# The block inversion and ten low parts move from GpSimd to VectorE

### What is the reference?

```python
hn = rmsnorm(x, norm1[l])
proj = hn @ w_in[l]
xr, yr, qkv_raw, z, rest = jnp.split(proj, SPLITS[:4], axis=-1)
...
xc, rc_new = causal_conv(xr, rg_conv_s[l], rg_conv_w[l])
...
qkv, gc_new = causal_conv(qkv_raw, gdn_conv_s[l], gdn_conv_w[l])
...
kkt = jnp.einsum("bhnid,bhnjd->bhnij", kb, k) * decay
A = jnp.eye(C, dtype=k.dtype) + jnp.where(strict, kkt, 0.0)
rhs = jnp.concatenate([v * beta[..., None], kb * jnp.exp(gc)[..., None]], axis=-1)
sol = lax.linalg.triangular_solve(A, rhs, left_side=True, lower=True, unit_diagonal=True)
...
x = x + jnp.concatenate([out_rg, out_gdn], axis=-1) @ w_out[l]
hf = rmsnorm(x, norm2[l])
x = x + (jax.nn.silu(hf @ w_gate[l]) * (hf @ w_up[l])) @ w_down[l]
...
y = rmsnorm(x, final_norm)
```

### What does the change do?

VectorE computes the low parts of units 2 to 11, at places between its evacuations, and all columns in every elimination step of the 32 by 32 blocks. The low part of unit 1 and the inversion of the samples' 8 by 8 blocks stay on GpSimd.

```diff
@@ -48,7 +48,6 @@
 WQ = P + HIST + HIST + LS
 BL = 32
 NB = P // BL
-SPLIT = 6
 
 
 BIG = [("k", 0), ("k", 1), ("x", 0), ("k", 2), ("k", 3), ("x", 1), ("v", 0), ("x", 2), ("v", 1), ("v", 2),
@@ -169,7 +168,7 @@
     es, us, ts = (A(n, [LS, H, LS]) for n in ("es", "us", "ts"))
     acomp8, xt8 = A("acomp8", [H, LS, LS]), A("xt8", [H, LS, LS])
     junk = A("junk", [P, H, P])
-    xtmp_low = junk[:, :, :].rearrange("p h m -> p (h m)")
+    xtmp = junk[:, :, :].rearrange("p h m -> p (h m)")
     rg_w = A("rg_w", [P, R, 2, P])
     h_own = A("h_own", [P, R, NO])
     rs_b = A("rs_b", [P, T])
@@ -190,7 +189,6 @@
     solve_at = A.at
     eg = [A(f"eg{s}", [P, H, P]) for s in range(2)]
     acomp, xt = A("acomp", [P, BL, BL]), A("xt", [P, BL, BL])
-    xtmp = A("xtmp", [P, max(SPLIT, 8) * (BL - max(SPLIT, 8))])
     ht_at = A.at
     ht = A("ht", [P, 2, KT, T], F32R)
 
@@ -258,8 +256,8 @@
     tap0, conv, silu_done = S("tap0_done"), S("conv_done"), S("silu_done")
     gr_done, d_mm, e_exp, ktr, sqk, small, ksc, gram, u_done = (
         S(n) for n in ("gr_done", "d_mm", "e_exp", "k_stat_tr", "sqk", "kscale_step", "kscale_done", "gram", "u_done"))
-    a_out, a_in, a8_in, sol, sol_low, sol8 = (
-        S(n) for n in ("a_out", "a_in", "a8_in", "sol", "sol_low", "sol8"))
+    a_out, a_in, a8_in, sol, sol8 = (
+        S(n) for n in ("a_out", "a_in", "a8_in", "sol", "sol8"))
     d_out, ts_in, d_turn = (S(n) for n in ("d_out", "ts_in", "d_turn"))
     d_ld = [S(f"d_ld{n}") for n in range(2)]
     gate_mm, rg_tanh, rg_t, rg_sq, rg_vec, rg_fin = (
@@ -299,7 +297,7 @@
     turned_at = {t: n for n, t in enumerate((1, 2, 3, 4, 5, 0, 6, 7, 8))}
     solved_at = {t: n for n, t in enumerate((1, 2, 3, 4, 5, 0, 6, 7, 8))}
     carried_at = {t: n for n, t in enumerate((1, 2, 3, 4, 5, 6, 7, 0, 8))}
-    SOL, SOL_LOW, SOL8 = 2 + 2 * (BL - 1), 2 * (BL - 1 - SPLIT), 2 + 2 * (LS - 1)
+    SOL, SOL8 = 2 + 2 * (BL - 1), 2 + 2 * (LS - 1)
     SCAN = 8
     EARLY = 4
     OUT_BANKS = [4, 5, 0, 1, 6, 4, 5, 6]
@@ -509,7 +507,6 @@
                 load_w(u)
 
             eng.wait_ge(sol, SOL)
-            eng.wait_ge(sol_low, SOL_LOW)
             eng.dma_start(scratch["d"].rearrange("c h b j i -> (c h b) j i"), xt[:, :, :]).then_inc(d_out, 16)
             eng.wait_ge(d_out, 16)
             for n, cs in enumerate(D_PARTS):
@@ -1308,9 +1305,9 @@
         def _(eng):
             def split(u):
 
-                if way(u) == 0:
+                if way(u) != 1:
                     low_part(eng, u)
-                elif way(u) == 1:
+                else:
                     w_raw, w_hi, _ = raw_part(eng, u)
                     eng.tensor_copy(w_hi, w_raw).then_inc(hi_done[way(u)], 1)
 
@@ -1362,7 +1359,7 @@
 
             def eliminations(first, last):
                 for j in range(first, last):
-                    eliminate(eng, xt, acomp, xtmp, 0, min(j + 1, SPLIT), j, sol, 2 + 2 * j)
+                    eliminate(eng, xt, acomp, xtmp, 0, j + 1, j, sol, 2 + 2 * j)
 
             def recur(j, *steps):
 
@@ -1396,7 +1393,9 @@
             eng.wait_ge(rs_done, 3)
             evacuate(0)
             evacuate(1)
+            split(2)
             convolve(0)
+            split(3)
             eng.wait_ge(gate_proj, 4)
             eng.wait_ge(graw_zero, 1)
             eng.tensor_tensor(graw[:, 0:NC, :], psum[:, 6, 0:NC * 2 * H].rearrange("p (c k) -> p c k", k=2 * H),
@@ -1407,9 +1406,11 @@
             eng.wait_ge(g_step, 1)
             eng.reciprocal(sp[:, 3, :], sp[:, 3, :]).then_inc(g_step, 1)
             for u in (2, 3, 4):
+                split(u + 2)
                 evacuate(u)
                 convolve(u)
             recur(0, *range(SCAN))
+            split(7)
             weigh(0)
 
             evacuate(5)
@@ -1418,12 +1419,14 @@
             weigh(2)
             weigh(3)
 
+            split(8)
             evacuate(6)
             weigh(4)
             weigh(5)
             convolve(6)
             weigh(6)
 
+            split(9)
             evacuate(7)
             recur(1, 0, 1, 2)
             weigh(7)
@@ -1431,11 +1434,13 @@
             convolve(7)
             weigh(8)
 
+            split(10)
             evacuate(8)
             convolve(8)
             eng.wait_ge(a_in, 16)
             eliminations(0, 10)
 
+            split(11)
             evacuate(9)
             recur(2, *range(SCAN))
             eliminations(10, BL - 1)
@@ -1733,8 +1738,6 @@
             eng.wait_ge(more_in, NMORE)
             history(0)
             history(1)
-            split(2)
-            split(3)
             count = [0]
 
             def keep_state(u):
@@ -1826,33 +1829,26 @@
                 eng.wait_ge(sem, 1)
                 eng.memset(x[:, :, :].rearrange("p j i -> p (j i)")[:, 0:n * n:n + 1], 1.0).then_inc(sem, 1)
 
-            split(4)
             keep_state(2)
             decay_rows(0)
             decay_rows(1)
-            split(5)
             rows_beside(4)
-            split(6)
             rows_beside(5)
-            split(7)
             finish_rg(0)
             prepare(0)
             rows_beside(6)
             prepare(1)
-            split(8)
             prepare(2)
             prepare(3)
             rows_beside(7)
             prepare(4)
             prepare(5)
             prepare(6)
-            split(9)
             rows_beside(8)
             prepare(7)
             prepare(8)
             unit(xt, BL, sol)
             finish_rg(1)
-            split(10)
 
             n = slice(0, NC)
             for n, cs in ((P, slice(0, NC)), (LS, slice(NC, MT))):
@@ -1869,14 +1865,7 @@
 
             rows_beside(9)
 
-            eng.wait_ge(a_in, 16)
-            eng.wait_ge(sol, 2)
-            for j in range(SPLIT, BL - 1):
-                eliminate(eng, xt, acomp, xtmp_low, SPLIT, j + 1, j, sol_low, 2 * (j - SPLIT))
-                if j == SPLIT + 2:
-                    split(11)
-                if j == 22:
-                    rows_beside(10)
+            rows_beside(10)
             finish_rg(2)
             history(10)
             keep_state(10)
@@ -1914,7 +1903,7 @@
                     unit(xt8, LS, sol8)
                     eng.wait_ge(a8_in, 16)
                     for j in range(LS - 1):
-                        eliminate(eng, xt8, acomp8, xtmp_low, 0, j + 1, j, sol8, 2 + 2 * j)
+                        eliminate(eng, xt8, acomp8, xtmp, 0, j + 1, j, sol8, 2 + 2 * j)
                 if t == 7:
                     finish_rg(3)
                     eng.wait_ge(rg_fin, 4 * R)
```

### What did one profiled run look like?

How to read it: one execution, slowest core, us unless ns; L and a number is a source line. 1 busy time by engine, 2 the same in 40 slices (tenths; PEclk the granted TensorE clock), 3 DMA queues, 4 the chain that set the end, 5 groups by cost and what they waited for, 6 DMA issues and landing times.

```text
span 472.6 us, 7974 instructions; the slowest of 8 cores (464.1 to 472.6 us)
## 1 busy us (share of the span) xinstructions
PE 428.5 (91%) x3142; PEld 401.5 (85%) x3142; DVE 233.8 (49%) x442; ACT 157.5 (33%) x330; POOL 158.6 (34%) x268
## 2 busy tenths in 40 slices
PE   0996899999899877996998999989999999999993
PEld 0994599798788776996997888979999999999993
DVE  2340275338744778999859778966121121110002
ACT  3364364396335723522403264203320000021110
POOL 0463468524763587894133522412000000000000
PEclk9999599999999997999899999979999999999998
DMA  7978201110120212223590295059998888810001
GB/s 193 279 226 273 103 1 46 44 46 26 31 56 7 58 50 90 91 90 105 112 336 4 70 300 217 1 182 332 302 325 308 285 287 282 287 43 1 1 1 47
DMA packets 30132, 65.45 MB, mean 138 GB/s; under 512 B 12552, under 2 KB 14600, under 8 KB 30096
## 3 DMA queue, kind: packets, MB, share of 16 engines
q1 hardware_dynamic: 30096, 64.95, 42.6%
HBM read 62.76 MB, written 2.19 MB: 137 GB/s over the span
## 4 chain that ended last, share of the span: by engine, by line
PE 59%; DVE 15%; DMA 8%; ACT 6%; issue 6%; POOL 5%; POOLq 0%; DVEq 0%; SPq 0%; ACTq 0%
PE psum L957 17%; PE psum L974 9%; PE psum L727 5%; DMA xs<-in_x_t 5%; DMA xin<-in_x 3%; DVE xt L434 3%; PE psum L134 3%; PE psum L864 3%; PE psum L136 3%; PE psum L135 3%; DVE xtmp L431 2%; PE psum L773 2%; PE psum L684 2%; PE psum L733 2%; PE psum L785 2%
## 5 line engine op out<-in xcount | busy, mean ns | idle before, releaser
L134 PE MATMUL psum<-ht,w_hi 128*128 128x344 f32 x288 | 102.8, 357 | 12.7 <-DVE w_lo L404 11.4
L135 PE MATMUL psum<-ht,w_hi 128*128 128x344 f32 x288 | 93.5, 325 | 0.0
L136 PE MATMUL psum<-ht,w_lo 128*128 128x344 f32 x288 | 93.3, 324 | 0.0
L957 PE MATMUL psum<-hfs,plain 128*128 128x136 f32 x704 | 81.9, 279 | 0.0
L957 PEld LDWEIGHTS psum<-hfs,plain 128*128 128x128 f32 x704 | 81.7, 190 | 0.0
L134 PEld LDWEIGHTS psum<-ht,w_hi 128*128 128x128 f32 x288 | 55.7, 193 | 17.6 <-issue 16.0
L135 PEld LDWEIGHTS psum<-ht,w_hi 128*128 128x128 f32 x288 | 55.6, 193 | 3.3 <-issue 2.2
L136 PEld LDWEIGHTS psum<-ht,w_lo 128*128 128x128 f32 x288 | 55.4, 192 | 0.0
L974 PE MATMUL psum<-hh,plain 128*128 128x136 f32 x352 | 42.1, 279 | 0.0
L974 PEld LDWEIGHTS psum<-hh,plain 128*128 128x128 f32 x352 | 41.4, 190 | 0.0
L1672 DVE TENSOR_TENSOR gu<-psum,rs_own 128x272 f32<-128x272 f32 x22 | 9.7, 442 | 63.4 <-PE psum L957 63.4
(11 more groups left out here) (240 smaller groups left out, 719.4 us busy)
## 6 DMA issues: line engine op xcount, KB each, us to landing
plain<-in_w SPq DMA_DIRECT2D x86, 512.0 KB, 6.0
w_raw<-in_w SPq DMA_DIRECT2D x12, 512.0 KB, 4.5
xs<-in_x_t SPq DMA_DIRECT2D x8, 516.0 KB, 8.4
xin<-in_x SPq DMA_DIRECT2D x8, 512.0 KB, 8.0
xo<-in_x_t SPq DMA_DIRECT2D x1, 544.0 KB, 14.8
out_y<-hf SPq DMA_DIRECT2D x2, 272.0 KB, 2.9
rg_w<-in_rg_w SPq DMA_DIRECT2D x1, 512.0 KB, 7.1
scratch_a<-uu SPq DMA_DIRECT2D x32, 16.0 KB
```

The lines of the kernel that those rows point to most:

```text
L134: pe.matmul(out, w_hi, x_hi, start=start, stop=False)
L135: pe.matmul(out, w_hi, x_lo, start=False, stop=False)
L136: return pe.matmul(out, w_lo, x_hi, start=False, stop=stop)
L957: mm = eng.matmul(bank(2 * (f % 2) + q, P, NO), plain[home(u)][:, d, :], hfs[:, d, :], start=d == 0, stop=d == KT - 1)
```

### How fast was the old version?

| what | value |
|---|---|
| time, median of 3 runs | 475.47 us (475.23 to 476.58) |
| profiled execution, its own time | 474.6 us |
| its span on the slowest core | 472.6 us |
| PE busy | 428.5 us (91%) |
| DVE busy | 233.8 us (49%), 442 instructions |
| POOL busy | 158.6 us (34%), 268 instructions |
| ACT busy | 157.5 us (33%) |
| low parts on POOL (L404) | 11, 28.5 us in all |
| chain that ended last, by engine | PE 59%, DVE 15%, DMA 8%, ACT 6%, issue 6%, POOL 5% |

### Did it help?

Faster: a run takes 1.1% less time than it did.

The changed kernel takes 471.44 us (median) against 475.35 us before; the ratio is 0.9888, 95% interval 0.9851 to 0.9926, which is 5.3 us of 475.35 (3.5 to 7.1). Its profiled execution took 471.44 us with a span of 469.4 us.

The account below looks back on a forecast made before the run. TensorE was taken as the busy engine up to about 224 us, with two waits set by VectorE; 1.5 us from the inversion and 2 us from its earlier start made 3.5 us off the path: 472.0 us, range 469.0 to 475.0.

Parts of the forecast that it names:

- The low parts: Splits moved to VectorE: each costs it 1.2 us, against GpSimd's 2.4 us, and often gives back over 2 us.
- the two waits for VectorE: TensorE's waits before about 224 us: 5.1 us for the third convolved x tile, 4.0 us for the eleventh evacuation.
- The one loss: Split of unit 9 stands before the unit-7 evacuation; its high part leaves ScalarE only at 160.8 us: about 2 us lost.
- The inversion: 62 updates: VectorE alone needs 23.5 us, shared 26 us; with split 11's 1.2 us within, about 1.5 us sooner.
- The earlier start: Inversion starts earlier because work ahead of it on VectorE is done sooner; 2 us of the gain.
- The third x tile: Convolved tile needed by the gates beside unit 9: done 2 to 3.5 us earlier.
- The step that failed: After the inversion: TensorE carries the 3.5 us to the end, and the blocks' exchange through DRAM moves along.
- The feared other side: VectorE waits at splits 5 to 9 for ScalarE's late high parts; inversion ends some 3 us later, 478.5 us; slower 0.12.

### Why the prediction had the direction and the range, and a gain too small

**The outcome.** Forecast were 472.0 us and a gain of 3.5 us; measured were 471.44 us and, by the ratio 0.9888 (0.9851 to 0.9926), a gain of 5.3 us (3.5 to 7.1). The main cause is that GpSimd and VectorE slow each other when both work on large operands in SBUF, and that the change takes GpSimd's share away. This is shown by experiment for the inversion and, together with its place in GpSimd's queue, for one of the ten low parts; for the others it is read from the traces. VectorE alone goes from the first to the last update of the inversion in 32.9 us, where sharing it took 34.9; with GpSimd doing unread products of the old shapes beside it, on data that nobody waits for, it took 37.8.

**How it looks in the trace.** Before the change a step of the recurrence meets a low part; timelines of POOL and DVE:

```profile
106.04 3.50 POOL L404 TENSOR_TENSOR w_lo<-w_raw,w_hi 128x1024 fp32r<-128x1024 f32 x1 [5.23 <-ACT w_hi L989]
```

```profile
103.31 3.96 DVE L1348 SCALAR_TENSOR_TENSOR kk<-raw,conv_w,kk 128x1035 f32<-128x1035 f32 x3 [2.88 <-ACT kk L1042]
107.19 3.44 DVE L1375 SCALAR_TENSOR_TENSOR rb_i<-rb_i,rb_xc 128x1035 f32<-128x1035 f32 x1
```

The step alone takes 1.23 us after the change:

```profile
108.81 1.23 DVE L1372 SCALAR_TENSOR_TENSOR rb_i<-rb_i,rb_xc 128x1035 f32<-128x1035 f32 x1
```

Before, it ended at 110.63, 1.09 us after GpSimd's end at 109.54. So it stood still until the low part was through, and a low part of 1.2 us on VectorE is cheaper for VectorE than one of GpSimd beside it. The low part lost time too: it took 3.50 us against a median of 2.40, as it began while the taps ran that end at 107.27. The Trainium skill (SBUF — State Buffer, "Who interferes with whom") says that a VectorE instruction with two SBUF inputs contends with a GpSimd instruction that reads SBUF, and that whichever issued first holds the shared read interface while the other blocks. The step at 107.19 and the low part at 106.04 agree. In the inversion the loss was less than a whole instruction: an update of 256 elements took 0.56 us beside GpSimd and 0.43 us alone.

**The low parts: right, as far as VectorE goes.** That a low part costs VectorE 1.2 us held (median 1.217). The key scales were to come up to 3 us earlier; counted from the evacuation of unit 4 the third came 4.4 us earlier (27.5 us behind it instead of 31.9), and from that evacuation to that of unit 6 the time went from 38.4 to 35.4 us. Moving the low parts alone did just that. But TensorE had slack there, and what it gained up to unit 8 was chiefly two waits for GpSimd's decay rows, 1.5 us in all, which vanished. The forecast had named only the two waits for VectorE, and left these out. In the timelines of PE and POOL before:

```profile
121.03 1.12 PE L652 MATMUL psum<-eg,cst 128*128 128x512 f32 x2 [0.71 <-POOL eg L1792]
134.81 1.12 PE L652 MATMUL psum<-eg,cst 128*128 128x512 f32 x2 [0.80 <-POOL eg L1792]
```

```profile
116.31 0.19 POOL L1809 COPY st_h<-rb_i 128x1 f32<-128x1 f32 x1 [6.78 <-DVE rb_i L1392]
```

Ahead of the first of them GpSimd waited 6.78 us for the end of the recurrence whose step stood still at 107.19; its key scale, VectorE's weighing and the decay row follow. That this step made the first wait is read from the trace and was not tried alone. The second follows the low part of unit 8. Putting the low part of unit 8 alone back on GpSimd brought back 0.7 us of the time to unit 8 and one such wait of 0.45 us; a delay of 4.7 us at the same place in GpSimd's queue, with operands of four elements, cost nothing in the end.

**The one loss: right.** The low part of unit 9 was to make VectorE wait about 2 us for ScalarE ahead of an evacuation. It waited 2.47 us, and moving it behind the first steps of the recurrence gained 2.1 us up to the end of the inversion. The way was longer than told: the evacuation held back a state copy of GpSimd, and this the key scale that the next weighing needs.

**The inversion: right, a little short.** 23.5 us for VectorE's updates with their gaps were forecast; 6.7 us (186.72 to 193.41) and 16.6 us (203.49 to 220.09) are 23.3. Of 1.5 us gain forecast for the whole stretch it became 2.0: on the slowest cores of the two traces, the updates with their gaps went from 26.4 to 23.3 us, where 26 to 23.5 were forecast, and the work between the tenth and eleventh step from 8.9 to 10.1, by the low part of unit 11 (1.22 us), with a wait of 0.84 us for TensorE behind it. An update of 120 elements in 0.28 us, which the forecast took as one beside an idle GpSimd, ran beside GpSimd's copies of three elements a partition. With only the inversion moved, the time from the evacuation of unit 8 to the last update fell by 1.3 us and the total to 0.992 (0.9894 to 0.9947) of that before.

**The earlier start: right in size, in part by luck.** 2 us were forecast; the way from the evacuation of unit 1 to the first update became 2.3 us shorter (0.6 of it in a stretch that scatters by as much). Of the other 1.7 us, 1.5 are the waits for decay rows that the forecast left out. The third x tile was to be done 2 to 3.5 us earlier, and was done 2.7 us earlier, counted from the evacuation of unit 4; TensorE's wait for it fell by 0.7 us only, as TensorE came earlier too. The three taps of that tile were to take about 4 us and took 5.14, and beside them GpSimd masks a 128x512 tile, which takes 1.26 us.

**The step that failed: that TensorE merely carries the gain to the end.** The forecast took the gain at the evacuation of unit 10 to be the gain of the whole kernel. TensorE added 1.1 us to it: from the evacuation of unit 10 to the end the time fell from 249.1 to 247.9 us. TensorE waits for that evacuation, 4.0 us before and 2.6 us after, and then runs at the lower clock for a while. Stretches of 2 us, with PE's busy time and count of matmuls behind the comma and the granted clock as third number from the end, before (the wait ends at 223.43) and after (221.47):

```profile
223.00:225.00 2.00, 1.57 (x7) 1.57 (x8) 1.97 (x4) 1.16 (x1) 1.31 (x2) 0.50 0.90 369
225.00:227.00 2.00, 2.00 (x11) 2.00 (x10) 1.97 (x2) 0.00 (x0) 0.00 (x0) 0.50 0.18 72
227.00:229.00 2.00, 2.00 (x10) 2.00 (x10) 1.97 (x3) 1.07 (x1) 1.19 (x1) 0.50 0.02 4
229.00:231.00 2.00, 2.00 (x18) 2.00 (x18) 1.97 (x2) 0.00 (x0) 0.00 (x0) 0.97 0.75 122
```

```profile
221.00:223.00 2.00, 1.53 (x11) 1.53 (x12) 1.96 (x4) 1.16 (x1) 1.30 (x2) 0.85 1.01 317
223.00:225.00 2.00, 2.00 (x10) 2.00 (x10) 1.97 (x2) 0.00 (x0) 0.00 (x0) 0.50 0.74 283
225.00:227.00 2.00, 2.00 (x15) 2.00 (x15) 1.97 (x3) 1.07 (x1) 1.19 (x1) 0.79 0.02 8
227.00:229.00 2.00, 2.00 (x20) 2.00 (x19) 1.96 (x2) 0.00 (x0) 0.00 (x0) 1.00 0.24 40
```

At 0.50 (1.2 GHz) the count of matmuls in a full 2 us is 10 or 11, at 1.00 (2.4 GHz) it is 20. From the end of the wait to the first rows of the inverse TensorE takes 12.7 to 12.9 us on six of eight cores before and 11.5 to 11.7 us on all eight after; with unread work beside the inversion, and a wait of 7.4 us, it takes 13.1. Which part of the change owns this microsecond stays open: with the inversion alone moved (wait 2.6 us) all cores show 11.7 us, but with the low parts alone moved (wait 3.5 to 3.8 us) five of six cores show 11.5 to 11.7, too. In every kernel here whose wait is 2.6 us, all eight cores show 11.5 to 11.7.

**The feared other side.** It was that VectorE, in order, stands ahead of its low parts for high parts that ScalarE makes late, and ends 3 us later. It did stand ahead of two, 3.95 us at that of unit 6 and 2.47 us at that of unit 9. The first hid behind an evacuation that waits for TensorE anyway; only the second cost time.

### What carries over to other kernels?

Work shared between VectorE and GpSimd on large SBUF operands can be slower than the same work on VectorE alone (34.9 and 32.9 us here): look whether an operation on VectorE is longer beside GpSimd than alone, and price the move by that difference and not by the two busy times. After moving work into an engine that runs in order, look for what each new wait holds back on other engines behind it (here a state copy and, behind it, a key scale). A wait of TensorE that becomes shorter may pay more than its length, so read the granted clock behind it.

### What was not expected of the hardware?

Tiny operations of GpSimd suffer as well: `kvar`, 128x4, takes 0.20 us alone and 1.19 or 1.20 us beside VectorE's taps and recurrence steps of 1.2 to 1.3 us, and the power behind it 2.0 us instead of 1.0. The same in the delay that was put into GpSimd's queue: three powers took 4.67 us instead of 3. A chain of small steps on GpSimd beside such VectorE instructions was thus a slow one here.
